# Router to first expert stage: gather channel-major in four pieces between the first products, two weight chunks requested earlier

**Trace summary.** The page is one execution under the profiler, slowest core; times in us unless marked ns, Lnnn a source line. Parts: engine busy times, 40 slices in busy tenths (PEclk is TensorE's granted clock), DMA queues, the critical chain, the costliest instruction groups (busy, mean ns, idle before and its releaser), DMA issues.

```text
span 1407.9 us, 16140 instructions
## 1 busy us (share of the span) xinstructions
PE 1376.7 (98%) x6438; PEld 673.5 (48%) x6438; DVE 441.5 (31%) x902; ACT 217.9 (15%) x403; POOL 27.9 (2%) x48
## 2 busy tenths in 40 slices
PE   9999999999999999999999999999999999999997
PEld 7788887677757633333333333333333332332322
DVE  5634345871461312221211312212113121121213
ACT  2220022052123411110101111011011010110102
POOL 0000002200000000000000000000000000000000
PEclk9999999999999999999999999999999999999999
DMA  7644446975379799999999999999999999999995
GB/s 256 210 154 154 175 142 200 376 268 190 118 283 398 284 413 428 429 425 430 427 430 427 430 427 429 428 429 429 428 428 429 430 427 430 427 430 426 431 426 228
DMA packets 71575, 497.25 MB, mean 353 GB/s; under 512 B 8752, under 2 KB 10216, under 8 KB 46824
## 3 DMA queue, kind: packets, MB, share of 16 engines
q1 hardware_dynamic: 65180, 477.94, 82.5%
q0 software_dynamic: 4432, 15.53, 3.0%
q10 hardware_dynamic: 1924, 3.23, 0.7%
HBM read 488.61 MB, written 8.24 MB: 353 GB/s over the span
## 4 chain that ended last, share of the span: by engine, by line
PE 83%; DMA 14%; DVE 2%; issue 1%; ACT 0%; SPq 0%; DVEq 0%
PE bank L1492 78%; DMA ring<-in_w_gate_up 8%; DMA flat<-in_w_gate_up 6%; PE bank L1503 4%; DVE wide L1418 1%; DMA flat<-in_x_prompt 0%; DVE wide L1475 0%; ACT wide L618 0%; PE bank L1946 0%; ACT L628 0%; ACT L658 0%; ACT wide L609 0%; SPq L506 0%; DVE wide L1466 0%; DVE wide L1395 0%
## 5 line engine op out<-in xcount | busy, mean ns | idle before, releaser
L1492 PE MATMUL bank<-ring,wide 128*64 128x512 f32 (+2 forms) x1696 | 405.5, 595 | 6.9 <-DMA ring<-in_w_gate_up 6.0
L1492 PE MATMUL bank<-wide 128*64 128x512 f32 (+6 forms) x1024 | 283.3, 574 | 8.7 <-DVE wide L1418 6.3
L1492 PE MATMUL bank<-tokT,ring 128*128 128x264 f32 x1152 | 266.0, 389 | 0.8 <-DVE tokT L959 0.8
L1492 PEld LDWEIGHTS bank<-ring,wide 128*64 128x64 f32 (+2 forms) x1696 | 132.4, 140 | 259.9 <-issue 246.1
L1492 PEld LDWEIGHTS bank<-tokT,ring 128*128 128x128 f32 x1152 | 217.8, 191 | 42.4 <-issue 6.4
L1492 PEld LDWEIGHTS bank<-wide 128*64 128x64 f32 (+4 forms) x1024 | 94.6, 152 | 171.9 <-issue 121.9
L609 ACT ACTIVATE wide<-bank 64x512 f32<-64x512 f32 (+3 forms) x104 | 58.2, 560 | 348.3 <-PE bank L1492 227.0
L1442 DVE TENSOR_SCALAR wide<-bank 128x512 f32<-128x512 f32 x32 | 22.1, 692 | 274.3 <-PE bank L1492 274.3
L1492 PE MATMUL bank<-flat,wide 128*64 128x512 f32 (+2 forms) x408 | 92.3, 589 | 3.7 <-DMA flat<-in_w_gate_up 3.7
L1492 PE MATMUL bank<-conv,wide 128*64 128x512 f32 (+1 forms) x400 | 91.1, 596 | 0.3 <-ACT wide L609 0.3
L890 ACT ACTIVATE wide<-wide 128x512 f32<-128x512 f32 x32 | 20.2, 630 | 428.6 <-DVE wide L1442 428.6
(11 more groups left out here) (257 smaller groups left out, 735.1 us busy)
## 6 DMA issues: line engine op xcount, KB each, us to landing
ring<-in_w_gate_up SPq DMA_DIRECT2D x64, 2048.0 KB, 26.1
ring<-in_w_down SPq DMA_DIRECT2D x32, 2048.0 KB, 28.1
flat<-in_w_gate_up SPq DMA_DIRECT2D x16, 2048.0 KB, 26.9
conv<-in_w_gate_up SPq DMA_DIRECT2D x16, 2048.0 KB, 25.5
wide<-in_w_gate_up SPq DMA_DIRECT2D x16, 2048.0 KB, 25.7
tokT<-in_w_gate_up SPq DMA_DIRECT2D x16, 2048.0 KB, 27.0
ring<-in_w_in SPq DMA_DIRECT2D x15, 2048.0 KB, 12.3
wide<-in_w_down SPq DMA_DIRECT2D x8, 2048.0 KB, 25.2
```

What stands on the lines that cost most here:

```text
L1492: last[0] = pe.matmul(out, lhsT, rhs, start=start, stop=stop)
```

**Old kernel.**

| what | value |
|---|---|
| time, median of 3 runs | 1410.58 us (1409.34 to 1411.57) |
| span of the profiled execution | 1407.9 us |
| PE busy | 1376.7 us, 98% |
| DVE busy | 441.5 us, 31% |
| ACT busy | 217.9 us, 15% |
| DMA | 497.25 MB, mean 353 GB/s |
| chain that ended last | PE 83%, DMA 14%, DVE 2%, issue 1% |

**Task.**

```python
def moe(hn, lw):                      # hn = rmsnorm(h, norm_moe), 264 tokens x 1024
    logits = hn @ lw['w_router'] + lw['b_router']        # 32 experts
    top_v, top_i = lax.top_k(logits, 4)
    gates = softmax(top_v)
    # every token goes to its 4 experts, and comes back weighted by its gates
    ...
def expert_ffn(xb, w_gu, b_gu, w_dn, b_dn):              # w_gu 1024 x 2048, w_dn 1024 x 1024
    gate, up = split(xb @ w_gu + b_gu)
    gate = minimum(gate, 7.0); up = clip(up, -7.0, 7.0)
    return ((up + 1.0) * gate * sigmoid(1.702 * gate)) @ w_dn + b_dn
```

**Patch.**

- The sums of squares are split: most of them are multiplied ahead of the last block's sum, against unit columns (`units`), so that only the last block's three products stand behind it.
- The ranks are computed without the totals of each expert; the totals (`total`) and the number of passes come later, between the first gate/up products.
- The bias products of the hidden layer stand in the waits of the router, and so do shorter products without use.
- For the first pair, the gather is written channel-major at once (`gather_turned`, the tokens as weights and the selection as the moving side), in four pieces; the second, third and fourth stand behind the first and second gate/up chunk. Copy and turning of the first pair are left out.
- The turning of the cache rows stands between the gate/up chunks of the first pair.
- The requests of the chunks in slots 6 and 8 stand right behind `so` 3, no longer behind `xo` 7 and `rs`. For them the squares are kept in another region.

```diff
-            for j, name, k in ((2, "so", 1), (4, "so", 1), (5, "so", 3), (0, "so", 3), (1, "xo", 3), (3, "xo", 7)):
+            for j, name, k in ((2, "so", 1), (4, "so", 1), (5, "so", 3), (0, "so", 3), (6, "so", 3), (8, "so", 3), (1, "xo", 3), (3, "xo", 7)):
                 filled(sp, name, k)
                 first_chunk(FIRST_SLOT.index(j))
-            first_chunk(3)
-            filled(sp, "rs")
-            first_chunk(8)
             filled(sp, "xtok", 5)
             first_chunk(7)
...
+            def spread_quarter(q, gathered, ready):
+
+                v.wait_ge(S[gathered], q % 2 + 1)
+                v.tensor_tensor(out=xg[:, 2 * q:2 * q + 2, :],
+                                in0=bank[4 + q][:, 0:256].rearrange("p (k n) -> p k n", k=2),
+                                in1=bc(gains[:, 2 * q:2 * q + 2], P), op=ALU.mult).then_inc(S[ready], 1)
...
+            def sum_last():
+
                 pe.wait_ge(S["h_squared"], 16)
-                for t, (c, n) in enumerate(TILES):
-                    mm(b[0:n, t:t + 1], rinv[:, c:c + n], ones[:, 0:1], True, False)
-                    mm(b[0:n, t:t + 1], sqo[:, KB - 1, c:c + n], ones[:, 0:1], False, True)
+                b = bank[BANK[JOB["rs", 0]]]
+                for t in (2, 0, 1):
+                    c, n = TILES[t]
+                    mm(b[0:n, 0:3], sqo[:, KB - 1, c:c + n], units[:, 3 * t:3 * t + 3], False, t == 1)
                 close("rs")
...
-            gather(1)
-            emptied(pe, "srow", 1)
-            pe.wait_ge(S["bias_in"], 112)
-            pe.wait_ge(S["crossed_in"], 96)
-            hidden_bias(first_pair, 0)
-            turn_rows(1)
...
+            def gather_turned(h, blocks):
+
+                for i in blocks:
+                    out = bank[4 + 2 * h + i // 2][:, i % 2 * P:i % 2 * P + P]
+                    for t in (0, 1):
+                        rows = xtok[:, t, 512 * h:512 * h + 512].rearrange("p (s d m) -> p s m d", d=P, m=2)
+                        mm(out, rows[:, i // 2, i % 2, :], selT[:, t, :], t == 0, False)
+                    rows = slice(32 * h, 32 * h + TS)
+                    ends = xtok[rows, 2, 0:512].rearrange("p (s d m) -> p s m d", d=P, m=2)
+                    mm(out, ends[:, i // 2, i % 2, :], selT[rows, 2, :], False, True)
...
+            pe.wait_ge(S["sel_ready"], 1)
+            pe.wait_ge(S["xtok_ready"], 3)
+            gather_turned(0, (0, 1))
+            last[0].then_inc(S["xg_gathered"], 1)
+            stay_warm(bank[7], 256)
...
+                if first:
+                    pe.wait_ge(S["xg_quarter"], 1)
+                    gate_up(0, 0)
+                    emptied(pe, "xtok", 5)
+                    gather_turned(0, (2, 3))
+                    last[0].then_inc(S["xg_gathered"], 1)
+                    emptied(pe, "rank")
+                    pe.wait_ge(S["xtok_ready"], 5)
+                    gather_turned(1, (0, 1))
+                    last[0].then_inc(S["xgt_turned"], 1)
+                    pe.wait_ge(S["xg_quarter"], 2)
+                    gate_up(0, 1)
+                    gather_turned(1, (2, 3))
+                    last[0].then_inc(S["xgt_turned"], 1)
+                    pe.wait_ge(S["xg_ready"], 1)
+                    gate_up(0, 2)
+                    b = free_bank(pe, "total")
+                    for t, (_, r) in enumerate(TILES):
+                        mm(b[:, 0:E], ones[0:r, :], msk[0:r, t], t == 0, t == 2)
+                    close("total")
+                    pe.wait_ge(S["raw_kept"], 1)
+                    cache_rows("mrow", 0, kept_x, 11)
+                    cache_rows("mrow", 1, kept_x, 11)
+                    pe.wait_ge(S["xg_ready"], 2)
+                    gate_up(0, 3)
+                    cache_rows("mrow", 2, kept_x, 11)
+                    cache_rows("mrow", 3, kept_x, 11)
+                    gate_up(1, 0)
+                    pe.wait_ge(S["cv_kept"], 1)
+                    cache_rows("srow", 0, kept_cv, 10)
+                    cache_rows("srow", 1, kept_cv, 10)
+                    gate_up(1, 1)
...
```

More of the change, by code:

```diff
@@ L88 @@
          ]
-PLAN += [("xo", 5, D_, (0, 1)), ("xtok", 3, A_, (3, 4, 5)), ("xo", 3, D_, (1, 0)), ("mrow", 1, A_, (0,)),
-         ("rt", 3, D_, (2, 6, 7)), ("rs", 1, A_, (1,)), ("xtok", 3, A_, (3, 4, 5)), ("mrow", 3, A_, (1, 6, 7)),
-         ("srow", 2, A_, (0, 3)), ("rank", 1, D_, (2,))]
+PLAN += [("xo", 5, D_, (0, 1)), ("xtok", 3, A_, (3, 4, 5)), ("xo", 3, D_, (1, 0)),
+         ("rs", 1, A_, (0,)), ("rt", 3, D_, (2, 6, 7)), ("xtok", 3, A_, (3, 4, 5)), ("rank", 1, D_, (6,)),
+         ("total", 1, D_, (4,)), ("mrow", 4, A_, (5, 4)), ("srow", 2, A_, (5, 4))]
 JOB, WHO, NAMES, BANK, PREV, _seen, _last = {}, [], [], [], [], {}, {}
@@ L240, in build @@
         stok = region(SCB, 8)[:, 0:2048].rearrange("p (g n) -> p g n", g=2)
-        sqo = projT[:, GB:GB + 8, :]
+        sqo = projT[:, R0:R0 + 8, :]
         moe = projT[:, 0:GB, :].rearrange("p a b -> p (a b)")
@@ L254, in build @@
         xg = cut(KB * P).rearrange("p (k n) -> p k n", k=KB)
+        gT = cut(T)
+        onehot = cut(2 * P).rearrange("p (u n) -> p u n", u=2)
         mrows, srows = [xtok[64:75, 2, :], xtok[96:107, 2, :]], moe[0:10, at[0] + 4096:at[0] + 5120]
@@ L259, in build @@
         ytok = cut(D)
-        gT = cut(T)
-        onehot = cut(2 * P).rearrange("p (u n) -> p u n", u=2)
         rkp = cut(3 * (MAXP + 1) * E).rearrange("p (t n) -> p t n", t=3)
@@ L271, in build @@
         rr, rfin = cut(4), cut(4)
+        units = cut(9)
         assert at[0] <= GB * T
@@ L300, in build @@
                  "mrows_out", "srows_out", "rows_kept", "k_out", "v_out", "fin_out", "y_out", "copy_out",
-                 "stage_done", "xy_full", "xgt_ready", "xgt_turned", "xg_ready", "scat_full", "scat_read", "turned",
+                 "stage_done", "xy_full", "xg_gathered", "xg_quarter", "xgt_ready", "xgt_turned", "xg_ready", "scat_full", "scat_read", "turned",
                  "gt_full", "g_ready", "sig_ready", "act_ready", "actT_ready", "ytok_ready", "gT_ready",
@@ L491, in _ @@
                 sp.dma_start(acc[64 + 32 * e:96 + 32 * e, 2, :], a["b_down"][0]).then_inc(S["crossed_in"], 16)
-            for j, name, k in ((2, "so", 1), (4, "so", 1), (5, "so", 3), (0, "so", 3), (1, "xo", 3), (3, "xo", 7)):
+            for j, name, k in ((2, "so", 1), (4, "so", 1), (5, "so", 3), (0, "so", 3), (6, "so", 3), (8, "so", 3), (1, "xo", 3), (3, "xo", 7)):
                 filled(sp, name, k)
                 first_chunk(FIRST_SLOT.index(j))
-            first_chunk(3)
-            filled(sp, "rs")
-            first_chunk(8)
             filled(sp, "xtok", 5)
             first_chunk(7)
-            sp.wait_ge(S["passes_ready"], 1)
-            n = sp.value_load(npass[0:1, 0:1], min_val=0, max_val=MAXP - 1)
             def refill(g, pair):
@@ L510, in _ @@
                 refill(g, g // 12)
+            sp.wait_ge(S["passes_ready"], 1)
+            n = sp.value_load(npass[0:1, 0:1], min_val=0, max_val=MAXP - 1)
             with sp.Fori(0, n * (PAIRS // 2) + (PAIRS // 2 - 1)) as it:
@@ L846, in raw_tokens @@
                     copy(acc[32:32 + TS, 2, 0:512], filled(s, "xtok", 5)[0:TS, 0:512])
+            s.wait_ge(S["v_out"], 16)
             for k in range(KB):
@@ L854, in _ @@
                     raw_tokens(0)
-            move("mrow", 0, mrows[0][:, 0:512], 512, 11)
             b = filled(s, "rs")
@@ L861, in _ @@
             emptied(s, "xtok", 4)
-            s.wait_ge(S["v_out"], 16)
             s.wait_ge(S["rr_ready"], 1)
@@ L865, in _ @@
             copy(xtok[0:TS, 2, 0:512], acc[0:TS, 2, 0:512], rr[0:TS, 2:3]).then_inc(S["xtok_ready"], 1)
-            for t, n in TILES_P:
-                copy(xtok[0:n, t, :], acc[0:n, t, :], rr[0:n, t:t + 1]).then_inc(S["xtok_ready"], 1)
-            for k in range(1, 4):
+            for h in range(2):
+                for t, n in TILES_P:
+                    cols = slice(512 * h, 512 * h + 512)
+                    copy(xtok[0:n, t, cols], acc[0:n, t, cols], rr[0:n, t:t + 1]).then_inc(S["xtok_ready"], 1)
+            s.wait_ge(S["lg_ready"], 1)
+            s.activation(gts, gts, ACT.Exp).then_inc(S["lg_exp"], 1)
+            for k in range(4):
                 move("mrow", k, mrows[k // 2][:, k % 2 * 512:k % 2 * 512 + 512], 512, 11)
@@ L871, in _ @@
                 move("srow", k, srows[:, 512 * k:512 * k + 512], 512, 10)
-            s.wait_ge(S["lg_ready"], 1)
-            s.activation(gts, gts, ACT.Exp).then_inc(S["lg_exp"], 1)
             def copy_rows(count):
@@ L879, in copy_rows @@
                     copy(xgt[:, 512 * h:512 * h + 512], bank[4 + h][:, :]).then_inc(S["xgt_ready"], 1)
-            copy_rows(1)
-            s.wait_ge(S["passes_ready"], 1)
-            n = s.value_load(npass[0:1, 0:1], min_val=0, max_val=MAXP - 1)
             def experts(at, first=False, final=False):
@@ L908, in experts @@
                 if not final:
-                    copy_rows(at(2, 3))
+                    copy_rows(at(2, 1))
```

(122 more changed lines are left out.)

**Estimate beforehand.** DMA transfers were taken to set the pace from about 500 us, with the end moving with TensorE's arrival at the ninth stage. Terms: -7.3 + 8.7 + 0.7 = +2.1 us, giving 1412.7 us, range 1408 to 1417.

**Effect.** New time over old: 1.0035, so close to no change.

The changed kernel takes 1415.84 us (median of 7 runs, 1414.83 to 1419.01) against 1411.16 us (median of 7 runs, 1409.34 to 1412.94) of the kernel before in the same session: ratio 1.0035, 95% interval 1.0025 to 1.0044. It is slower by about 4.9 us. The profiled execution has a span of 1413.9 us, 6.0 us more than before.

What follows compares the result with a forecast made beforehand.

Steps and rivals of the forecast that it cites:

- The step that the transfers set the pace behind the first pair, and only TensorE's arrival at the ninth stage moves the end: From about 500 us: DMA sets the pace at 428 GB/s; the end moves with TensorE's arrival at the first down product.
- The step that gave the two earlier requests nothing: At 460 to 470 us: two early chunks fill about 9 us of missing transfer, but refills cannot use it; gain nothing.
- The first product earlier by 7.3 us: First gate/up product of the first pair: starts near 478.4 us instead of 485.7, a gain of 7.3 us.
- The selection was to come 2 us earlier: Ahead of the gather: shorter sums and totals off the chain bring the selection about 2 us earlier.
- The quarter of the gather with its scaling: Ahead of the first gate/up product: a quarter of the gather with its scaling takes about 2 us.
- The work between the products, forecast as 8.7 us: Between the first pair's products: TensorE gains gather 4.7 us, totals 0.8 us and cache turns 3.2 us, 8.7 us in all.
- The three later quarters of the gather: Between the first pair's products: 36 passes at 0.13 us, 4.7 us.
- The totals and cache turns: Between the first pair's products: totals, 6 passes, 0.8 us, and 24 cache turns from idle time, 3.2 us.
- The wait of 0.7 us for ScalarE's sigmoid: ScalarE's cache copies end just before its sigmoid, with a table load behind them; 0.7 us of wait added.
- The way to the other side: First product near 477 us, 1.3 us of thinned transfers gone: end near 1408 us; faster by over 0.2% given 0.14.

**Why the prediction was right, and which terms were off.**

The direction and the time were right within the range: 1412.7 us was forecast in a range of 1408 to 1417, 1415.84 us was measured, a loss of 4.9 us by the ratio (1.0035) against a forecast of 2.1 us. Slower by over 0.2% had been given 0.37 and no difference 0.49, so the size was underrated. In what follows a refill is a transfer of a later weight chunk, requested when TensorE has finished an older one, and the ninth stage is the first half of the first down product of the first pair.

**Main cause.** Before the ninth stage of the first pair TensorE has no slack, and the change puts about 10.4 us of other work among the first six gate/up chunks (6.6 us of gather, 3.8 us of totals and cache turns), while it starts the first of them only 5.2 us earlier. The first down product starts 5.85 us later (526.23 against 520.38 us), the refill that waits for that stage is requested 5.85 us later, and the profiled span is 6.0 us longer. In the kernel before, useless products of 4.51 us put at that place alone raised the time by 4.5 us. With the row gather put back and the cache turns taken off TensorE, the changed kernel took 1410.4 us, no different from the kernel before (ratio 0.9994, interval 0.9985 to 1.0003).

**The step that the transfers set the pace behind the first pair, and only TensorE's arrival at the ninth stage moves the end, held.** From the start of the first down product to the end it is 887.5 to 888.6 us in all eight kernels, whatever was changed ahead of it. One useless product in each of the 14 pairs between the first and the last, 8.7 us of busy time, left the time at a ratio of 1.0002 (0.9989 to 1.0015); TensorE's waits for transfers fell from 10.9 to 2.2 us. The transfers move 428 GB/s from 600 to 1380 us with every kernel. The Trainium skill, "DMA: Bandwidth & Descriptors", in its section "Where 436 GB/s comes from", gives a ceiling of 435 GB/s for the ports; the 428 of this trace, at a share of 1.01, lie just below it. They lie above the limit of about 358 GB/s that the same section says binds for transfers between HBM and SBUF, so that here, with one core at work, the measurement decides.

That it is the ninth stage, and not one of the three before it, was not separated: in the changed kernel the refills of the sixth to the ninth stage all go out 5.85 us later. The trace points to the ninth, since the transfers run out just before its refill (16 GB/s from 530 to 531 us in the changed kernel) and are back at 410 GB/s from 534 us.

**The step that gave the two earlier requests nothing held.** They filled the hole of 460 to 470 us (408 GB/s instead of 49), and the queue ran dry later, at 480 to 510 us (204 to 274 GB/s), since the refills wait for TensorE. With the requests alone put back the kernel took 1415.59 us, the same as with them moved.

**The first product earlier by 7.3 us was too much; it was 5.2 us.** The selection was to come 2 us earlier, so that the gather could begin at about 476.4 us; it was ready at 477.56, and the gather began 0.75 us earlier than before (477.66 against 478.41). The four experts were chosen at 473.75 us, 1.1 us earlier than before (474.82), but TensorE was then in a useless product and in the bias products that had been put into that wait, and began the ranks only at 475.07, where before it was at hand at 474.87. So TensorE came 1.3 us late to the ranks, because of work that was meant to fill a wait and ran over its end. The quarter of the gather with its scaling took 2.8 us instead of 2 (2.23 us of products).

**The work between the products, forecast as 8.7 us, was 10.4 us, and the split chunks added 0.7.** The three later quarters of the gather took 6.6 us instead of 4.7; this is the most mis-sized term of the work. Its passes were priced at 0.13 us by the cache turns, which turn tiles of 11 columns; a pass of the gather, a product that loads token blocks of 128 columns as weights, took 0.186 us (48 passes, 8.9 us). The number of columns alone does not explain this: in the kernel before, the turning of the gathered rows loads 128 columns too, with the same stride, and took 0.15 us a pass (8 passes, 1.22 us). What makes the products dearer than turns was not separated. The Trainium skill, "TensorE: Matmul & The Clock Gate", section "Back-to-back issue gap", says that the spacing in a stream of weight loads and products is set by both operations. The trace is in line with that, since 24 loads last 4.26 us beside 4.45 us of their products, but its 186 ns a pass stand against the skill's 81 ns at 128 moving columns, which is not given for float32. The totals and cache turns, 4.0 us by forecast, took 3.8. A chunk that stands alone takes 3.58 us, in a row of six 3.47 (20.82 / 6); the forecast had no term for this.

**The wait of 0.7 us for ScalarE's sigmoid did not come.** In the kernel after, the first turning of the activations (512.41 us) follows the last product of that stretch with no wait in the chain. VectorE had only just finished (its last step 511.53 to 512.22 us), so it was near.

Corrected, the sum is -5.2 + 10.4 + 0.7 = +5.9 us, against 5.85 us in the chain. Two terms were off by about 2 us each, both towards too small a loss, and the missing wait gave back 0.7; the range was wide enough to hold this. That the median rose by less (4.7 us) than the profiled span (6.0 us) is within the spread of single executions: at the start of the output projection the changed kernel was already 0.45 us later (433.20 against 432.74 us), and over the eight kernels that start lies between 432.42 and 433.20 us.

**The way to the other side was priced too low.** A first product at 477 us instead of 478.4, with 1.3 us of thinned transfers gained, was said to end near 1408 us. By its own terms it comes to 1412.7 - 1.4 - 1.3 = 1410.0 us.

**Parts.** With the row gather put back alone the time fell by 3.0 us to 1412.83; without the cache turns on TensorE it fell by 3.9 us to 1411.92 (3.2 us of it between the first gate/up and the first down product). Both together brought it to 1410.38.

**What to carry to other kernels.**

Ask which single event releases the stretch that is bound by transfers, and count all work of the engine in front of that event, not the time to its first product: work moved out of an idle wait into the busy stretch behind it is paid in full, even where the first product starts sooner. Filling an earlier hole in the transfers brought nothing here, as long as the refills waited for the same event. Price a product by a row of a product of the same shape, not by a turn, and let fillers end before what they wait for is ready.

**What the runs showed of the hardware that was not expected.**

A pass of the gather, with 128 columns of weights and 128 moving columns in float32, takes 0.186 us (48 passes, 8.9 us, 16 of them over the 8 sample tokens alone), with about 0.17 us of weight load beside it. A turn of 11 columns takes 0.13 us a pass, and a turn of 128 columns 0.15 us (8 passes, 1.22 us). Gathering directly in channel-major form by such products was thereby dearer on TensorE than gathering rows and turning them: 8.9 us against 4.76 and 1.2 us.

TensorE was busy for 98% of the time in both kernels, and yet 8.7 us of useless work in the later pairs cost nothing (ratio 1.0002), while 4.5 us in the first pair cost 4.5 us.
